# Expert gates as one product of 64 columns per token, both halves side by side, summed on VectorE

## The chip, the core and the metric

The kernel runs on one core of one Trainium2 chip. The time is the device time of one execution in microseconds (us); several executions are timed and the median counts. The engines are TensorE (PE in the rows; PEld is its weight load), VectorE (DVE), ScalarE (ACT), GpSimd (POOL) and the DMA queues. They run side by side and wait for each other through semaphores.

## What is computed

Two transformer blocks, each of two layers, over 256 tokens with 1024 features. The part that matters here is the mixture of 16384 experts at the end of each layer of the first block. For each token, 8 heads pick 16 experts each, with softmax gates; the reference, cut:

```python
experts = (e1 * N_KEYS + e2)                 # 128 chosen experts per token, e1 and e2 in 0..127
gates = jax.nn.softmax(sv, axis=-1)          # one gate for each of them
hid = jax.nn.gelu(jnp.einsum("td,tkd->tk", xi, u_tab[ei]))
out = jnp.einsum("tk,tkd->td", gi * hid, v_tab[ei])
```

The kernel gathers nothing: it computes the hidden value of every expert for every token, multiplies it by a gate that is zero for experts not chosen, and multiplies by the whole second table.

## The kernel before

**Phases.** The 128 values of `e2` are cut into four quarters of `EQ` = 32. For each layer the table `PHASES` gives the order: U0, U1, V0, U2, V1, U3, V2, V3. A U phase streams 32 tiles of the first table through TensorE (24 products of 256 columns per tile, fp32 split into a high and a low half) and ScalarE writes the gelu of each into `GH`. A V phase streams 32 tiles of the second table and accumulates in banks 4 to 7. Before a quarter's V phase its `GH` must be multiplied by the gates. Those of quarter 0 are made during U1, of quarter 1 during U2, of quarter 2 during U3, of quarter 3 during V2.

**A gate step.** A quarter has `GS` = 16 gate steps of `BT` = 16 tokens. For each, VectorE's `spread` builds one-hot matrices: `Aoh` (which `e1` each of a token's 128 choices has; L2081), `Boh` (which `e2`; L2084), and `Bg`, the one-hot times the gate, as two f16 parts whose sum is the gate (L2089, two instructions; they wait for `Boh` through the semaphore `b_hot`). TensorE's `gate` then makes, for each token, `Aoh` times part 0 plus `Aoh` times part 1, accumulated in PSUM: 32 products of 32 columns per step, into bank 2 or 3 in turn. VectorE's `gated` (L2099) multiplies `GH` by that bank. `Aoh` and `Bg` exist twice, so `spread` runs two steps ahead and waits for `g_mm`, the end of the product that read the same buffer.

**Order around it.** In U2, U3 and V2 a gate step stands ahead of every second tile; in U1, ahead of tiles in the pattern `GATED_U1`, which is three times "gate, tile, tile" and once "gate, tile", four times over, after 4 tiles without gates. All of U2, U3 and V2 but the last 8 tiles is a hardware loop on VectorE, with semaphore values in registers; U1 is written out. For each tile ScalarE casts the high half (`hi`, L1207) right after the gelu of the tile three before (L1436), and VectorE then makes the low half (`lo`, L1698), which TensorE needs for the last third of the tile. VectorE's order at a gate step is `gated`, `spread` for the step after next, then `lo`, and `lo` again for the next tile.

**Ends of phases.** A V phase begins when ScalarE's `h_high` (L1380) and VectorE's `h_low` (L2105) have split the first rows of the finished `GH`. ScalarE waits for that until the last gate step's multiply (`gm_ev`).

Of the kernel before, what the change touches and what calls it, by code (L numbers as in the profile page):

```python
# [12 lines left out]
ALU = mybir.AluOpType  # L13
# [7 lines left out]
T = 256  # L21
# [5 lines left out]
NQ = 4  # L27
EQ = NKEY // NQ
BT = 16
GS = T // BT  # L30
N_GATE = NQ * GS
R = 8
RAW, SPL = 4, 4
LEAD = 3
# [218 lines left out]
def after(eng, sem, value):  # L253

    if not isinstance(value, int) or value > 0:
        eng.wait_ge(sem, value)  # L256
# [17 lines left out]
def build(nc, wts, mod_d, cst_d, keys_d, mla_d, bias_d, x_d, ctx_d, out_d, stop_after=None):  # L274
    ctx = ExitStack()
    with ctx:
# [133 lines left out]
        mix2 = sq2  # L410
        HA4 = HA[:, :].rearrange("p (a c t) -> p a c t", a=2, c=C)
        MOD_TIMES = [(0, 1), (0, 5), (1, 1), (1, 5), (2, 1), (2, 5), (3, 0), (3, 2)]
        MOD_PEER = [("v", 0), ("v", 1), ("v", 3)]
        mod_in_peer = [HA4[:, i, 4:8, 0:T] for i in range(2)]
        mod_in_ffn = [arena[:, o:o + 4 * T].rearrange("p (a t) -> p a t", a=4)
# [127 lines left out]
        def _(pe):  # L543
# [133 lines left out]
            for l in range(L):  # L677
# [123 lines left out]
                for pi, (kind, q, qb) in enumerate(PHASES):  # L801
                    base = p0 + pi * EQ
                    after(pe, S("mod_out"), 3 * l + sum(p[0:2] in MOD_PEER for p in PHASES[:pi]))

                    def tile(s, it=0, kind=kind, q=q, base=base):

                        if kind == "u":
                            pe.wait_ge(S("h_ev"), NKEY * l + q * EQ + s + 1 + R * it)
                            feature_tile(base + s, bank[s % 2][:, 0:T], *Hx, it)
                            return  # L810
                        gh, gl = Hh[:, s % MV, 0:T], Hl[:, s % MV, 0:T]
                        w = high(base + s, it)
                        pe.wait_ge(S("mv_lo"), NKEY * l + q * EQ + s + 1 + R * it)
                        for g in (gh, gl):
                            for i in range(4):
                                mm(bank[4 + i][:, :], g[:, (i // 2) * P:(i // 2 + 1) * P], wide(w, i % 2), False, False)
                        w = rest(base + s, it)
                        for i in range(4):
                            m = mm(bank[4 + i][:, :], gh[:, (i // 2) * P:(i // 2 + 1) * P], wide(w, i % 2), False, False)
                        m.then_inc(S("tile_done"), 1)  # L820

                    def gate(s, it=0, qb=qb):

                        n = N_GATE * l + qb * GS + s + R // 2 * it
                        pe.wait_ge(S("a_ready"), n + 1)
                        pe.wait_ge(S("b_ready"), n + 1)
                        after(pe, S("gm_ev"), n - 1)
                        for i in range(BT):
                            for part in range(2):
                                m = mm(bank[2 + s % 2][:, i * EQ:(i + 1) * EQ], Aoh[s % 2][:, i // 2, :, i % 2],  # L830
                                       Bg[s % 2][:, part, i // 2, :, i % 2], part == 0, part == 1)
                        m.then_inc(S("g_mm"), 1)

                    if pi == 1:
                        for s in range(GATELESS):
                            tile(s)
                            if s != GATES_TURN:
                                continue
                            pe.wait_ge(S("gate_ready"), l + 1)
                            for tt in range(2):  # L840
                                for i in range(3):
                                    m = nc.tensor.transpose(bank[2 + tt][:, i * P:(i + 1) * P], gte[:, tt, i, :], ident)
                                m.then_inc(S("gt_mm"), 1)
                        pe.wait_ge(S("gt_ev"), 2 * (l + 1))
                        for i, what in enumerate(GATED_U1):
                            if what == "g":
                                gate(GATED_U1[:i].count("g"))
                            else:
                                tile(GATELESS + GATED_U1[:i].count("t"))
                        for i in range(4):  # L850
                            mm(bank[4 + i][:, :], zerob[:, 0:P], zerow, True, False)
                        continue

                    def body(it, tile=tile, gate=gate, qb=qb):
                        for s in range(R):
                            if qb is not None and s % 2 == 0:
                                gate(s // 2, it)
                            tile(s, it)

                    if l == L - 1 and pi == len(PHASES) - 1:  # L860
                        for it in range(EQ // R):
                            for s in range(R):
                                tile(s, it)
                                if it == EQ // R - 2 and s == 6:
                                    mod_fold(5)
                                if it == EQ // R - 1 and s == 0:
                                    mod_turn(5)
                                if it == EQ // R - 1 and s == 0:
                                    context_sums()
                                if it == EQ // R - 1 and s == 2:  # L870
                                    norm_spread("c0")
                        continue
                    if (kind, q) in MOD_PEER:
                        g = 3 * l + MOD_PEER.index((kind, q))

                        def mod_body(it, tile=tile, g=g):
                            for s in range(R):
                                tile(s, it)
                                if last(it) and s == 5:
                                    mod_fold(g)  # L880
                                if last(it) and s == 6:
                                    mod_turn(g)

                        steps(pe, EQ // R, False, mod_body, True)
                        continue
                    steps(pe, EQ // R, False, body)
# [760 lines left out]
        def _(dve):  # L1647
# [158 lines left out]
            for l in range(L):  # L1806
# [286 lines left out]
                def gated(it, s, qb):  # L2093

                    n = N_GATE * l + qb * GS + s + R // 2 * it
                    dve.wait_ge(S("g_mm"), n + 1)
                    at = bass.ds(it * (R // 2 * BT) + s * BT, BT)
                    g = GH[qb % 2][:, :, at]
                    v.tensor_tensor(g, g, bank[2 + s % 2][:, 0:BT * EQ].rearrange("p (t e) -> p e t", t=BT),  # L2099
                                    ALU.mult).then_inc(S("gm_ev"), 1)  # L2100

# [9 lines left out]
                for pi, (kind, q, qb) in enumerate(PHASES):  # L2111
# [13 lines left out]
                    if pi == 1:  # L2125
                        lo(base + GATELESS - 1 + LEAD)
                        for i, what in enumerate(GATED_U1):
                            n = GATED_U1[:i].count("g")
                            if what == "g":
                                gated(0, n, qb)  # L2130
                                if n + 2 < GS:
                                    spread(0, n + 2, qb)
                                if n + 1 == GS:
                                    following_low()
                            else:
                                lo(base + GATELESS + GATED_U1[:i].count("t") + LEAD)
                        continue

                    def body(it, kind=kind, q=q, qb=qb, base=base, mods={}):
                        for s in range(R):  # L2140
                            if kind == "v" and (s + 2 < R or not last(it)):
                                h_low(it, s + 2, q)
                            if mods and s and (it, s - 1) in mods:
                                mod_mac(mods[it, s - 1])
                            if qb is not None and s % 2 == 0:
                                gated(it, s // 2, qb)
                                if s + 4 < R or not last(it):
                                    spread(it, s // 2 + 2, qb)
                            if last(it) and s % 2 == 0 and s + 4 >= R and following[2] is not None:
                                spread(0, (s + 4 - R) // 2, following[2])  # L2150
                            if last(it) and s == R - 1:
                                following_low()
                            lo_next[0] = base + s + LEAD
                            lo(base + s + LEAD, it)
# [301 lines left out]
```

## Time and profile before

| | us |
|---|---|
| median of 2 timed runs | 3128.88 |
| lowest and highest | 3125.11, 3132.65 |
| the profiled execution's own time | 3134.55 |
| its span on the core, first to last instruction | 3132.7 |
| busy in the span: TensorE / VectorE / ScalarE | 3058.0 / 2271.7 / 1376.4 |

The profiled execution is 5.7 us above the median. A row of a timeline gives the start, the duration, the engine, the line, the operation with its output and input, the count, and in brackets the idle time ahead of it. Consecutive rows of one engine overlap by a little, since the next instruction starts before the one before has fully ended; the step from one start to the next is what an instruction costs its engine. TensorE's granted clock in the gate phases is 1.00 of 2.4 GHz.

### The profile page before, as it was taken

The page shows a single profiled execution, that of the slowest core. Times are in us where ns is not written, and L with a number is a line of the kernel's source. Part 1 is how long each engine was busy: PE and PEld are TensorE (multiplying, and loading weights), DVE is VectorE, ACT ScalarE, POOL GpSimd, SP SyncE. Part 2 cuts the span into 40 slices and gives each one's busy share as a digit, 9 for nine tenths or more (in the row PEclk, how much of TensorE's full clock was granted, in tenths as well). Part 3 has the DMA queues.
Part 4 walks back from the last instruction along what each step waited for, and adds up shares of the span by engine and source line. Part 5 has one row for each costly group of instructions (what it writes and reads, how often), then busy time and mean ns, then how long its engine had stood idle before and what let it go on. Part 6 is the DMA issues. An engine that isn't in the chain of part 4 may idle for free. (4 is left out here: it accounts for less than half of the span.)

```text
span 3132.7 us, 59178 instructions
## 1 busy us (share of the span) xinstructions
PE 3058.0 (98%) x22446; PEld 2675.2 (85%) x22446; DVE 2271.7 (73%) x3842; ACT 1376.4 (44%) x2167; POOL 248.3 (8%) x195
## 2 busy tenths in 40 slices
PE   8899999999999989999999999999999999999999
PEld 7699988989888869998998988776678877886999
DVE  7678877787887868887777798775547674576446
ACT  5445344443444544534344344444532223446444
POOL 0064000000000007200000000100001010001000
PEclk9999999999999999999999999999999999999999
DMA  4245555474555324546556456420026552232354
GB/s 166 84 139 195 169 200 203 157 247 157 164 181 208 128 75 155 201 163 226 178 181 224 158 168 207 162 88 21 1 74 209 188 197 85 86 109 88 128 182 155
DMA packets 131891, 478.44 MB, mean 153 GB/s; under 512 B 14592, under 2 KB 16640, under 8 KB 131328
## 3 DMA queue, kind: packets, MB, share of 16 engines
q1 hardware_dynamic: 115904, 416.72, 39.8%
q0 software_dynamic: 15808, 59.25, 5.8%
q8 instruction: 122, 2.00, 0.3%
q14 instruction: 57, 0.47, 0.1%
HBM read 474.87 MB, written 1.05 MB: 152 GB/s over the span
## 5 line engine op out<-in xcount | busy, mean ns | idle before, releaser
L1698 DVE TENSOR_TENSOR Wl<-ring,Wh 128x1024 fp32r<-128x1024 f32 x720 | 878.7, 1222 | 559.1 <-ACT Wh L1207 556.9
L545 PE MATMUL bank<-HR,Wh 128*128 128x256 f32 (+1 forms) x7488 | 1142.9, 303 | 6.6 <-DVE HR L1918 4.0
L1207 ACT CAST Wh<-ring 128x1024 fp32r<-128x1024 f32 x788 | 824.4, 1047 | 609.4 <-PE bank L545 608.7
L545 PEld LDWEIGHTS bank<-HR,Wh 128*128 128x128 f32 x7488 | 1011.9, 191 | 65.4 <-issue 13.8
L545 PE MATMUL bank<-HR,Wl 128*128 128x256 f32 (+1 forms) x3744 | 610.1, 299 | 10.1 <-DVE Wl L1698 10.1
L545 PE MATMUL bank<-Wh,HR 128*128 128x512 f32 x2304 | 577.1, 393 | 1.1 <-DVE HR L2105 0.8
L545 PEld LDWEIGHTS bank<-HR,Wl 128*128 128x128 f32 x3744 | 523.5, 191 | 34.0 <-DVE Wl L1698 11.6
L545 PEld LDWEIGHTS bank<-Wh,HR 128*128 128x128 f32 x2304 | 428.4, 188 | 96.2 <-issue 8.4
L545 PE MATMUL bank<-arena 128*128 128x32 f16 (+5 forms) x5128 | 310.3, 214 | 15.4 <-DVE arena L1877 6.2
L545 PE MATMUL bank<-Wl,HR 128*128 128x512 f32 x1152 | 306.0, 389 | 0.0
L1436 ACT ACTIVATE arena<-bank 128x256 f32 (+1 forms) x256 | 98.5, 385 | 470.3 <-PE bank L545 470.1
L545 PEld LDWEIGHTS bank<-arena 128*128 128x128 f16 (+3 forms) x5128 | 226.7, 113 | 86.2 <-issue 44.0
L545 PEld LDWEIGHTS bank<-Wl,HR 128*128 128x128 f32 x1152 | 216.2, 188 | 45.3
L2401 POOL TENSOR_TENSOR Wl<-ring,Wh 128x1024 fp32r<-128x1024 f32 x68 | 164.0, 2419 | 101.1 <-ACT Wh L1207 100.9
L2081 DVE TENSOR_TENSOR arena<-arena 128x2048 f16<-128x2048 f16 x128 | 155.9, 1218 | 0.1
L2410 POOL DMA_DIRECT2D HA<-mods x48 | 36.0, 750 | 1361.1 <-DVE arena L1672 1024.0
L545 PE MATMUL bank<-FR,Wh 128*128 128x512 f32 (+1 forms) x704 | 132.0, 340 | 8.1 <-DVE modv L1681 8.1
L545 PEld LDWEIGHTS bank<-FR,Wh 128*128 128x128 f32 x704 | 110.6, 192 | 23.0 <-DVE modv L1681 8.5
L1674 DVE SCALAR_TENSOR_TENSOR arena<-arena,csil 128x1024 f32<-128x1024 f32 x84 | 104.1, 1280 | 6.8 <-DMA arena<-mods 4.7
L2105 DVE TENSOR_TENSOR HR<-arena,HR 128x256 fp32r<-128x256 f32 x256 | 106.8, 420 | 1.1 <-ACT HR L1380 0.9
L1674 DVE SCALAR_TENSOR_TENSOR arena<-HA,csil,arena 128x1024 f32<-128x1024 f32 x84 | 107.1, 1316 | 0.0
L2089 DVE TENSOR_TENSOR arena<-arena 128x512 f16<-128x512 f16 x256 | 97.4, 421 | 12.2
(254 smaller groups left out, 2164.6 us busy)
## 6 DMA issues: line engine op xcount, KB each, us to landing
ring<-weights SPq DMA_DIRECT2D x788, 512.0 KB, 3.4
HA<-mods POOLq DMA_DIRECT2D x48, 512.0 KB, 4.1
arena<-mods POOLq DMA_DIRECT2D x48, 512.0 KB, 3.6
arena<-bias POOLq DMA_DIRECT2D x16, 256.0 KB, 3.2
arena<-keys POOLq DMA_DIRECT2D x2, 1024.0 KB, 5.3
arena<-mla POOLq DMA_DIRECT2D x1, 1536.0 KB, 6.6
X<-x SPq DMA_DIRECT2D x1, 1024.0 KB, 6.6
X<-context POOLq DMA_DIRECT2D x1, 1024.0 KB, 7.2
```

The costliest lines, as they stand in the source:

```text
L545: return nc.tensor.matmul(out, lhsT, rhs, start=first, stop=last)
L1207: nc.scalar.copy(Wh[:, i % SPL], ring[:, i % RAW]).then_inc(S("hi_done"), 1)
L1436: nc.scalar.activation(o, bank[s % 2][:, 0:T], ACT.Gelu_apprx_tanh).then_inc(S("h_ev"), 1)
L1674: m = v.scalar_tensor_tensor(out=out[:, j], in0=w, scalar=by, in1=out[:, j], op0=ALU.mult, op1=ALU.add)
L1698: v.tensor_tensor(Wl[:, i % SPL], ring[:, i % RAW], Wh[:, i % SPL], ALU.subtract).then_inc(S("lo_done"), 1)
L2081: v.tensor_tensor(Aoh[s % 2], pairs(if12h[:, 0, at]).broadcast_to([P, BT // 2, P, 2]), iotar.unsqueeze(1).broadcast_to([P, BT // 2, P, 2]) ...
L2089: m = v.tensor_tensor(Bg[s % 2][:, part], Boh[s % 2], pairs(gpart[:, part, at]).broadcast_to([P, BT // 2, EQ, 2]), ALU.mult)
L2105: v.tensor_tensor(Hl[:, s % MV, 0:T], GH[q % 2][:, bass.ds(it * R + s, 1), :] .rearrange("p o t -> p (o t)"), Hh[:, s % MV, 0:T], ALU.subt ...
L2401: nc.gpsimd.tensor_tensor(Wl[:, i % SPL], ring[:, i % RAW], Wh[:, i % SPL], ALU.subtract)\
L2410: pool.dma_start(mod_slot(n), mod_d[n].rearrange("p (a b) -> p a b", a=4)).then_inc(S(f"mod_in{n % 2}"), 16)
```

## The change

In U1, U2 and U3 a gate step makes one product of 64 columns for each token, with part 0 and part 1 of `Bg` side by side, so 16 products in place of 32. Eight tokens fill bank 2 and eight bank 3; both banks serve every step. VectorE then adds the two parts of each bank with a `tensor_reduce` over pairs (512 elements in, 256 out) into the new SBUF area `gate_sum`, signals `gs_ev`, waits for that itself, and multiplies `GH` by `gate_sum`. TensorE waits with the next step's products until `gs_ev` says that both banks have been read. `spread` of the step after next now stands ahead of `gated`. V2 keeps the old form, but its steps 0, 4, 8 and 12 wait for the multiply of the step directly before, not the one before that.

```diff
+N_SIDE = (NQ - 1) * GS
...
+        gate_sum = HA4[:, 1, 2:4, 0:T]
...
-                        after(pe, S("gm_ev"), n - 1)
+                        if kind == "u":
+                            after(pe, S("gs_ev"), N_SIDE * l + qb * GS + s + R // 2 * it)
+                            for i in range(BT):
+                                at = 2 * EQ * (i % (BT // 2))
+                                m = mm(bank[2 + i // (BT // 2)][:, at:at + 2 * EQ].rearrange("p (d e) -> p d e", d=2),
+                                       Aoh[s % 2][:, i // 2, :, i % 2], Bg[s % 2][:, :, i // 2, :, i % 2], True, True)
+                            m.then_inc(S("g_mm"), 1)
+                            return
+                        after(pe, S("gm_ev"), n - 1 if s else n)
...
+                    if qb < NQ - 1:
+                        i = N_SIDE * l + qb * GS + s + R // 2 * it
+                        after(dve, S("gm_ev"), n)
+                        for b in range(2):
+                            m = v.tensor_reduce(gate_sum[:, b, :], bank[2 + b][:, :].rearrange("p (t d e) -> p t e d", d=2, e=EQ), AXX, ALU.add)
+                        m.then_inc(S("gs_ev"), 1)
+                        dve.wait_ge(S("gs_ev"), i + 1)
+                        g = g.rearrange("p e (b t) -> p e b t", b=2)
+                        v.tensor_tensor(g, g, gate_sum.rearrange("p b (t e) -> p e b t", e=EQ), ALU.mult).then_inc(S("gm_ev"), 1)
+                        return
...
                             if what == "g":
-                                gated(0, n, qb)
                                 if n + 2 < GS:
                                     spread(0, n + 2, qb)
+                                gated(0, n, qb)
...
+                                if kind == "u" and (s + 4 < R or not last(it)):
+                                    spread(it, s // 2 + 2, qb)
                                 gated(it, s // 2, qb)
-                                if s + 4 < R or not last(it):
+                                if kind == "v" and (s + 4 < R or not last(it)):
                                     spread(it, s // 2 + 2, qb)
```

VectorE's order in U1 at the second gate step, before (line numbers of the kernel before; L1698 is `lo`):

```order
L2099 TENSOR_TENSOR arena<-arena,bank 128x32x16 [waits g_mm]
L2081 TENSOR_TENSOR arena<-arena 128x2048 [waits g_mm]
L2084 TENSOR_TENSOR arena<-arena 128x512
L2089 TENSOR_TENSOR arena<-arena 128x512 [waits b_hot]
L2089 TENSOR_TENSOR arena<-arena 128x512
L1698 TENSOR_TENSOR Wl<-ring,Wh 128x1024 [waits hi_done] x2
```

And the same place in the changed kernel, whose line numbers are 11 to 19 higher (L1709 is `lo`, L2092 to L2100 `spread`):

```order
L2092 TENSOR_TENSOR arena<-arena 128x2048 [waits g_mm]
L2095 TENSOR_TENSOR arena<-arena 128x512
L2100 TENSOR_TENSOR arena<-arena 128x512 [waits b_hot]
L2100 TENSOR_TENSOR arena<-arena 128x512
L2114 TENSOR_REDUCE HA<-bank 128x256 [waits gm_ev,g_mm]
L2114 TENSOR_REDUCE HA<-bank 128x256
L2118 TENSOR_TENSOR arena<-arena,HA 128x32x16 [waits gs_ev]
L1709 TENSOR_TENSOR Wl<-ring,Wh 128x1024 [waits hi_done] x2
```

The reading of PSUM moved from ahead of `spread` to behind it, and one instruction became three, the last of which waits for the two ahead of it.

TensorE at the third gate step of U1, before (the rows on `HR` are the tile's 24 products):

```order
L545 MATMUL bank<-arena 128x32 [waits gm_ev,b_ready,a_ready]
L545 MATMUL bank<-arena 128x32 x31
L545 MATMUL bank<-HR,Wh 128x256 [waits hi_done,h_ev]
L545 MATMUL bank<-HR,Wh 128x256 x15
L545 MATMUL bank<-HR,Wl 128x256 [waits lo_done]
L545 MATMUL bank<-HR,Wl 128x256 x7
```

And in the changed kernel:

```order
L548 MATMUL bank<-arena 128x64 [waits gs_ev,b_ready,a_ready]
L548 MATMUL bank<-arena 128x64 x15
L548 MATMUL bank<-HR,Wh 128x256 [waits hi_done,h_ev]
L548 MATMUL bank<-HR,Wh 128x256 x15
L548 MATMUL bank<-HR,Wl 128x256 [waits lo_done]
L548 MATMUL bank<-HR,Wl 128x256 x7
```

The place of the step among the tiles is the same; half of its products are gone, and its first waits for VectorE's reading of the step directly before (`gs_ev`) instead of the multiply of the step two before (`gm_ev`).

## Rows read from the trace of the kernel before

**Rows 1.** Windows, layer 0, U1 with gates, then U2: length, busy us, clock, DMA
```profile
330.37:425.94 95.57, 95.57 (x1191) 94.52 (x1189) 76.78 (x105) 38.06 (x60) 0.00 (x0) 1.00 0.50 162
...
515.60:622.10 106.50, 106.38 (x1280) 105.50 (x1276) 78.09 (x105) 41.71 (x65) 0.00 (x0) 1.00 0.46 153
```
**Rows 2.** Timeline of PE, U2, from one gate step to the next
```profile
561.98 0.97 PE L545 MATMUL bank<-arena 128*128 128x32 f16 x32
562.79 2.15 PE L545 MATMUL bank<-HR,Wh 128*128 128x256 f32 x16
564.78 1.12 PE L545 MATMUL bank<-HR,Wl 128*128 128x256 f32 x8
565.74 2.08 PE L545 MATMUL bank<-HR,Wh 128*128 128x256 f32 x16
...
568.62 0.97 PE L545 MATMUL bank<-arena 128*128 128x32 f16 x32
```
**Rows 3.** Timeline of DVE, U2, the same stretch
```profile
563.62 1.23 DVE L1698 TENSOR_TENSOR Wl<-ring,Wh 128x1024 fp32r<-128x1024 f32 x1 [1.33 <-ACT Wh L1207]
564.77 0.68 DVE L2099 TENSOR_TENSOR arena<-arena,bank 128x512 f32 x1
565.36 1.22 DVE L2081 TENSOR_TENSOR arena<-arena 128x2048 f16<-128x2048 f16 x1
566.50 0.42 DVE L2084 TENSOR_TENSOR arena<-arena 128x512 f16<-128x512 f16 x1
567.06 0.76 DVE L2089 TENSOR_TENSOR arena<-arena 128x512 f16<-128x512 f16 x2
567.74 1.22 DVE L1698 TENSOR_TENSOR Wl<-ring,Wh 128x1024 fp32r<-128x1024 f32 x1
570.26 1.23 DVE L1698 TENSOR_TENSOR Wl<-ring,Wh 128x1024 fp32r<-128x1024 f32 x1 [1.31 <-ACT Wh L1207]
```
**Rows 4.** Timeline of ACT, U2, the same stretch
```profile
562.27 0.38 ACT L1436 ACTIVATE arena<-bank 128x256 f32 x1 [1.55 <-PE bank L545]
562.55 1.04 ACT L1207 CAST Wh<-ring 128x1024 fp32r<-128x1024 f32 x1
```
**Rows 5.** Timeline of DVE, U1, start of `spread` and what follows it
```profile
353.73 1.22 DVE L2081 TENSOR_TENSOR arena<-arena 128x2048 f16<-128x2048 f16 x1
...
355.99 1.22 DVE L1698 TENSOR_TENSOR Wl<-ring,Wh 128x1024 fp32r<-128x1024 f32 x1
```
**Rows 6.** Lines of DVE by form: count, busy us, mean ns of one
```profile
L2291 DVE TENSOR_REDUCE col<-bank 128x1 f32<-128x512 f32 x24 | 15.8, 685 | 11.2 <-PE bank L545 11.2
...
L1776 DVE TENSOR_TENSOR HR<-arena,HR 128x512 fp32r<-128x512 f32 x16 | 11.0, 685 | 0.3
...
L2058 DVE TENSOR_REDUCE arena<-arena 128x16 f32<-128x256 f32 x2 | 0.8, 415 | 0.0
```
**Rows 7.** Timeline of DVE, second block, two reductions in a row
```profile
2201.74 1.28 DVE L2291 TENSOR_REDUCE col<-bank 128x1 f32<-128x512 f32 x2
```
**Rows 8.** Timeline of PE, last gate step of U1 and start of V0
```profile
421.49 0.97 PE L545 MATMUL bank<-arena 128*128 128x32 f16 x32
...
425.94 2.19 PE L545 MATMUL bank<-Wh,HR 128*128 128x512 f32 x8
```
**Rows 9.** Timeline of DVE, the same stretch
```profile
424.18 0.68 DVE L2099 TENSOR_TENSOR arena<-arena,bank 128x512 f32<-128x512 f32 x1
425.33 0.76 DVE L2105 TENSOR_TENSOR HR<-arena,HR 128x256 fp32r<-128x256 f32 x2 [0.47 <-ACT HR L1380]
```
**Rows 10.** Timeline of PE, start of V2 (first tile, second gate step)
```profile
818.74 2.09 PE L545 MATMUL bank<-Wh,HR 128*128 128x512 f32 x8
...
824.30 0.96 PE L545 MATMUL bank<-arena 128*128 128x32 f16 x32
```
**Rows 11.** Timeline of DVE, start of V2 (first `h_low`, first gate multiply)
```profile
817.97 0.75 DVE L2105 TENSOR_TENSOR HR<-arena,HR 128x256 fp32r<-128x256 f32 x2
...
820.95 0.68 DVE L2099 TENSOR_TENSOR arena<-arena,bank 128x512 f32 x1
```

More of the change, by code:

```diff
@@ L820, in tile, with gate @@
                         m.then_inc(S("tile_done"), 1)
-                    def gate(s, it=0, qb=qb):
+                    def gate(s, it=0, qb=qb, kind=kind):
                         n = N_GATE * l + qb * GS + s + R // 2 * it
```

## The prediction, made before the changed kernel was run

> **What bounds the kernel now.** I read the windows of the phases first, then the timelines of the three engines over one gate step, then the lines that price operations like the new ones. In U1 and U2 TensorE is busy for all of the stretch (95.57 of 95.57 us, 106.38 of 106.50) at granted clock 1.00, its 2.4 GHz level; VectorE is busy for 76.78 and 78.09 [rows 1]. So TensorE sets the pace here, and the question is how close VectorE stands behind it. In U2 a step repeats every 6.64 us (561.98 to 568.62): 0.81 for the gate product, 2.95 and 2.88 for two tiles [rows 2]. In the same 6.64 VectorE idles only ahead of the second `lo`, which would have started at 567.74 + 1.14 = 568.88 and starts at 570.26, when ScalarE's cast arrives [rows 3]. That is 1.38 of slack and 5.26 of work. ScalarE is not near a limit: gelu and cast take 0.28 + 1.04 per tile [rows 4].
>
> **TensorE's gain.** 32 products of 32 columns take 0.81, 25 ns each; 8 products of 256 columns take 0.96 (564.78 to 565.74), 120 ns each [rows 2]. No row has 64 columns in f16. Bounds: 25 ns, no dearer than 32 columns (0.41 a step), and 50 ns, no gain (0.81). The line through both points gives 25 + 32/224 * 95 = 39 ns, 0.62 a step; I take that, 0.19 us saved in each of 96 steps, 18 us if TensorE alone decided.
> The Trainium skill (TensorE: Matmul & The Clock Gate, Wait — 56ns, not 53.3ns?) gives warm products N/2.4 + 2.5 ns and a floor of about 25 ns between starts, which the 32-column row meets; at 64 columns that is an estimated 29 ns, 0.47 a step, and would make my sum some 5 us smaller.
>
> **VectorE's bill.** Removed: one multiply from PSUM, 0.59 (564.77 to 565.36) [rows 3]. Added, all on one engine:
> - Two reductions of 512 PSUM elements. Two in a row take 1.28, the second's whole 0.685 included [rows 6, 7], so 0.60 each. Those rows write one number; mine write 256. A reduction of 256 into 16 takes 0.415 [rows 6], no more than the elementwise 0.42 over 256 [rows 9], so groups look free. Lower bound: two elements a cycle, 0.33. Upper: one more cycle per output, (0.685 - 0.415)/256 = 1.05 ns each, 0.27 more, 0.87. I take 0.60, since the row with groups shows no surcharge.
> - A multiply with both inputs in SBUF. 512 such elements last 0.685 [rows 6], as the one from PSUM does, so 0.60.
> - VectorE's wait for its own `gs_ev`. The model is `Boh`, whose successor waits for it: it lasts 0.42 and the next starts 0.56 after it, 0.14 past its end, where an unheld successor starts 0.08 to 0.09 ahead of the end (563.62 + 1.23 against 564.77) [rows 3]. That is 0.23 in the loop. In U1, where the wait values are constants, all of `spread` takes 2.26 (353.73 to 355.99) [rows 5] against 2.38 (565.36 to 567.74) [rows 3], so there it is 0.11. Bounds: 0, and 0.4 if the extra waits on register values add a second gap.
> Behind this wait stand the multiply and the next `lo`. The other new wait of VectorE (`gm_ev`) is for its own multiply one step back, long done.
> Sum: 1.20 + 0.23 + 0.60 - 0.59 = 1.44 us more per step in U2 and U3, 1.32 in U1. VectorE's slack was 1.38.
> The Trainium skill (VectorE: DVE Perf Modes, The perf-mode tier table) says that `tensor_reduce` has only a one-element-per-cycle program and advises keeping it off hot paths; the 0.685 for 512 agrees, and with two elements a cycle the sum would fall to about zero (below).
>
> **Where it ends: U2, U3.** VectorE's step becomes 5.26 + 1.44 = 6.70; TensorE's 6.64 - 0.19 = 6.45. VectorE becomes the pace, 0.06 above today. About 11 of a phase's 16 steps (the loop, after the first) pay that, +0.7; the last four, outside the loop or without `spread`, go at TensorE's pace, -0.8. So about -0.2 for a phase, -0.4 per layer.
>
> **U1.** Here the new wait on `gs_ev` binds. VectorE reaches its gate work 2.79 after a step's products start (561.98 to 564.77), because the `lo` ahead waits for the tile just ended, its gelu and its cast [rows 2 to 4]. Then come `spread` 2.26, the reductions 1.20 and about 0.1 until the result is written: the next step's products cannot start before 6.35 after this one's. With two tiles between steps TensorE needs 6.45 anyway and gains 0.19 on each of 12 gaps, -2.3. But after every fourth step only one tile follows, and the gap of 0.81 + 2.95 = 3.76 becomes 6.35: +2.59, three times, +7.8. What waits behind the stalled step are the tiles, and with them gelu, cast and `lo`, so nobody catches up. U1: +5.5 per layer. Against VectorE's total there, 7 `lo` of 1.14 and 4 steps of 2.26 + 0.59 + 1.32, that is 24.7 in a group of 7 tiles, the chain's 3 * 6.45 + 6.35 = 25.7 is longer, so the chain decides.
>
> **The ends.** U1 to V0: the last gate multiply starts at 424.18, the first `h_low` at 425.33 and it ends at 425.75; V0's products start at 425.94, 4.45 after the last step's [rows 8, 9]. With 1.32 more ahead of the multiply's end, `h_low` ends at 427.07 and V0 starts at about 427.1: +1.2. U3 to V2: first `h_low` ends at 817.97 + 0.42 = 818.39, V2 starts at 818.74 [rows 10, 11]; 1.3 to 1.4 later on VectorE leaves about +1.2 of stall. V2's stronger wait costs nothing: the multiply of its step 0 starts at 820.95 and ends at 821.63, while the next step starts at 824.30 [rows 10, 11]; if VectorE were over 2.6 us later there it would show, and with the lag of 1.2 it isn't. At V2's step 0 it falls together with the stall already counted.
>
> **Sum.** Per layer +5.5 - 0.4 + 1.2 + 1.2 = +7.5; two layers +15. The profiled execution would go from 3134.55 to 3150; it lies 5.7 above the median, so on the median 3128.88 + 15 = **3144**.
>
> **Rivals.**
> 1. *TensorE keeps the pace, faster.* Place: U2, U3. It decides if VectorE's step falls below 6.45, that is if the two reductions cost under 0.95 together. For: nothing in the rows but the unknown inner pair; against: 0.685 for 512. With 0.33 each and TensorE at 0.47 a step (0.34 saved): U2 and U3 -10.2, U1 12 * -0.34 + 3 * (5.81 - 3.76) = +2.1, ends about +1, so -7 a layer, 3115. With TensorE at 0.62 the same reductions give -1 to -2 in all: no change, 3127.
> 2. *Reductions over pairs cost more.* At 0.87 each a loop step is 7.24: +0.6 for 13 steps, +7.8 per phase; U1's chain 6.89: 3 * 3.13 + 12 * 0.25 = +12.4; ends +3.4. That is +31 a layer, 3192. At 0.70, +0.2 a step, it is about a third of the way, 3160.
> 3. *The wait on its own result is dearer in the loop* (0.4): +0.17 for 11 steps of four phases, +7.5, 3152. On the same side: 64 columns cost 50 ns and TensorE gains nothing; then the terms of -0.19 fall away, 12 steps of U1 and about 8 of U2 and U3, +3.8 a layer, 3152.
> 4. *The stall in U1 doesn't come*, if VectorE works ahead of what I read (its `lo` need not wait for the cast). Against: `lo` idles until ACT in every step [rows 3]. It would leave the sum at -2.3 - 0.4 + 2.4 a layer, no change, 3128.
>
> **How the numbers follow.** Forecast with its small variants (3133 to 3156): 0.60. Rival 1 with its weak form: 0.10, a third of it at 3115. Rival 2: 0.15, of that 0.04 near or beyond 3192. Rival 3 beyond 3156, several small things adding up: 0.10. Rival 4: 0.05. The predicted time is the forecast's, 3144. The range from 3122 to 3172 leaves out the strong form of rival 1 and the upper half of rival 2, about 0.12 in all. A measurement of this kernel tells about 2% (63 us) from no change: faster by that would be under 3066, beyond even 18 us of TensorE's gain, 0.01; slower needs over 3191, the far end of rival 2, 0.04; within 2%, 0.95.
>
> **What would show it.** Right: steps in U2 about 6.70 apart and VectorE without idle time there; one-tile gaps of U1 near 6.35 with TensorE waiting for VectorE's `HA`; reductions of 0.685 with 0.60 from start to start; 64-column products in about 0.62 a step; V0 and V2 each entered about 1.2 later; V1, V2's inside and V3 unchanged. Wrong: reductions over 0.75, steps of U2 at 6.45 or less, one-tile gaps below 5, or a time outside the range with the same clock.

## The result, and the profile after

The changed kernel takes **3182.42 us** (median of 2 runs, 3180.09 to 3184.75) against 3128.88 before. The ratio on record is **1.0182**, 95% interval 1.0166 to 1.0198; these two medians alone give 1.0171, and later medians of the kernel before are a little lower, 3125.76 and 3126.35. It is slower by some 54 us, above the range of the prediction (3122 to 3172). The direction was right, VectorE's bill and the stall in U1; the size was not.

The profiled execution lies at 3180.09 us, span 3178.3. Part 1 of its page, busy time by engine: VectorE has 2431.3 us of work, and TensorE's busy share is 96%, so the page as a whole looks like a kernel that TensorE bounds.

```profile
PE 3038.1 (96%) x20910; PEld 2646.8 (83%) x20910; DVE 2431.3 (76%) x4034; ACT 1376.5 (43%) x2167; POOL 248.5 (8%) x195
```

The windows of the same two stretches as [rows 1] say otherwise (length, busy us of PE, PEld, DVE, ACT, POOL, granted clock, DMA share, GB/s). First U1 from its first gate step to V0, then U2 from its first gate step to V1:

```profile
328.13:438.60 110.47, 96.57 (x934) 93.81 (x932) 103.41 (x137) 37.94 (x60) 0.00 (x0) 0.95 0.44 144
528.01:639.00 110.99, 103.31 (x1026) 100.69 (x1025) 104.38 (x137) 41.98 (x65) 0.00 (x0) 1.00 0.45 147
```

U1 went from 95.57 to 110.47 us. TensorE, which had no idle time there, now idles for 13.9 us of it and VectorE is busy for 94%. In U2 TensorE idles for 7.7 us. VectorE has become the pace in both. Why its step is longer than forecast stands in its own timeline of one step of U2 (start, us, instruction, idle before and what ended it; L2114 are the reductions, L2118 the multiply, L1709 `lo`, L2092 to L2100 `spread`), the answer to [rows 3]:

```profile
582.21 1.28 DVE L2114 TENSOR_REDUCE HA<-bank 128x256 f32<-128x512 f32 x2
583.64 1.12 DVE L2118 TENSOR_TENSOR arena<-arena,HA 128x512 f32 x1
584.68 2.34 DVE L1709 TENSOR_TENSOR Wl<-ring,Wh 128x1024 fp32r<-128x1024 f32 x2
586.95 1.21 DVE L2092 TENSOR_TENSOR arena<-arena 128x2048 f16<-128x2048 f16 x1
588.09 0.41 DVE L2095 TENSOR_TENSOR arena<-arena 128x512 f16<-128x512 f16 x1
588.64 0.76 DVE L2100 TENSOR_TENSOR arena<-arena 128x512 f16<-128x512 f16 x2
589.32 1.28 DVE L2114 TENSOR_REDUCE HA<-bank 128x256 f32<-128x512 f32 x2
```

From start to start: reductions and the wait for their signal 1.43 (582.21 to 583.64), multiply **1.04** (to 584.68), two `lo` 2.27, `spread` 2.37, together 7.11, without a gap. The prediction had 1.43, 0.60, 2.29 and 2.38, together 6.70. The whole difference is the multiply. The lines by form (count, busy us, mean ns of one) say the same of all 96 steps, whose multiplies stand in two rows of 48:

```profile
L2114 DVE TENSOR_REDUCE HA<-bank 128x256 f32<-128x512 f32 x192 | 123.1, 683 | 0.0
L2118 DVE TENSOR_TENSOR arena<-arena,HA 128x512 f32 x48 | 54.1, 1128 | 6.8
L2118 DVE TENSOR_TENSOR arena<-arena,HA 128x512 f32<-128x512 f32 x48 | 53.9, 1123 | 1.7
```

TensorE in the same stretch, the answer to [rows 2]:

```profile
583.55 0.65 PE L548 MATMUL bank<-arena 128*128 128x64 f16 x16 [0.57 <-DVE HA L2114]
584.04 2.15 PE L548 MATMUL bank<-HR,Wh 128*128 128x256 f32 x16
...
590.75 0.64 PE L548 MATMUL bank<-arena 128*128 128x64 f16 x16 [0.72 <-DVE HA L2114]
```

The products of a step take 0.49 (583.55 to 584.04), and each step waits 0.6 to 0.7 for the reductions (`HA` is the memory in which `gate_sum` lies). In U1, the one-tile gap (from the start of a step to that of the next, with one tile between them) and the first gap behind it:

```profile
349.13 0.64 PE L548 MATMUL bank<-arena 128*128 128x64 f16 x16 [0.44 <-DVE HA L2114]
...
356.05 0.65 PE L548 MATMUL bank<-arena 128*128 128x64 f16 x16 [3.33 <-DVE HA L2114]
356.53 3.12 PE L548 MATMUL bank<-HR,Wh 128*128 128x256 f32 x16
...
363.86 0.65 PE L548 MATMUL bank<-arena 128*128 128x64 f16 x16
```

The one-tile gap is 6.92 (349.13 to 356.05), where it was 3.76. The next gap is 7.81 (to 363.86), though no instruction waits in it: 16 products on `Wh` take 3.12, where they take 2.15 in U2 above. The windows around it have the granted clock (columns as in the windows above: it is the third figure from the end); the last row belongs to the entry of V2:

```profile
352.00:356.00 4.00, 0.72 (x7) 0.52 (x5) 3.93 (x8) 1.32 (x2) 0.00 (x0) 1.00 0.74 245
356.00:360.00 4.00, 3.95 (x35) 3.98 (x36) 3.96 (x5) 0.00 (x0) 0.00 (x0) 0.67 0.22 44
360.00:364.00 4.00, 4.00 (x36) 3.96 (x36) 3.92 (x6) 1.33 (x2) 0.00 (x0) 0.91 0.30 111
...
844.00:848.00 4.00, 4.00 (x11) 3.04 (x10) 3.86 (x8) 0.00 (x0) 0.00 (x0) 0.50 0.68 238
```

So TensorE stood still for 3.33 us, and ran part of the next 8 us at its lower level, 1.2 GHz (a clock of 0.50; the windows of 0.67 and 0.91 mix the two levels). The same happens at the entry of V2, where it waits 2.70 us for `h_low` (L2126) and the 8 products on `Wh` behind the wait then last 3.78, where they lasted 2.09 before [rows 10]:

```profile
842.64 3.78 PE L548 MATMUL bank<-Wh,HR 128*128 128x512 f32 x8 [2.70 <-DVE HR L2126]
...
851.15 0.97 PE L548 MATMUL bank<-arena 128*128 128x32 f16 x32
```

VectorE works through the group of four steps (349.13 to 377.24) almost without a break: its only idle time there is 1.56 us, for a cast that comes late behind the late tile (timeline of VectorE):

```profile
365.51 1.23 DVE L1709 TENSOR_TENSOR Wl<-ring,Wh 128x1024 fp32r<-128x1024 f32 x1 [1.56 <-ACT Wh L1218]
```

Of TensorE's waits (total us, times, longest) those for `HA` are new:

```profile
PE bank L548 <- DVE HA L2114: 54.0, 64, 3.3
```

The stretches of layer 0, from the starts in the timelines of TensorE (the two kernels in the last columns are experiments, below):

| stretch, us | before | changed | e1 | e8 |
|---|---|---|---|---|
| U1, first gate step to V0 | 95.6 | 110.5 | 105.7 | 91.8 |
| U2, first gate step to V1 | 106.7 | 111.0 | 105.6 | 101.4 |
| U3, first gate step to V2's second | 112.8 | 122.8 | 113.3 | 108.3 |
| sum against before | | +29.2 | +9.5 | -13.5 |

The change costs 29.2 here and as much in the second layer, where the stretch from U1's first gate step to V2's second goes from 493.9 to 522.8. From the last of these steps to the end the changed kernel needs 1299.7 us and the profiled execution of before 1308.6; the experiments on the changed kernel all need 1299 to 1302, so that these 9 us belong to that one execution of before, which lay 5.7 over its median.

### The profile page after: what moved, and what is told of

Same layout as the page of the kernel before. It is cut to its first block and busy times, and to the rows that moved or that the text cites. A ratio compares the mean times of both kernels' runs of the same rounds, so it can differ in the third digit from the quotient of the medians.

```text
span 3178.3 us, 56417 instructions
## 1 busy us (share of the span) xinstructions
PE 3038.1 (96%) x20910; PEld 2646.8 (83%) x20910; DVE 2431.3 (76%) x4034; ACT 1376.5 (43%) x2167; POOL 248.5 (8%) x195
## 5 line engine op out<-in xcount | busy, mean ns | idle before, releaser
L1709 DVE TENSOR_TENSOR Wl<-ring,Wh 128x1024 fp32r<-128x1024 f32 x720 | 872.9, 1222 | 442.4 <-ACT Wh L1218 440.1
L548 PE MATMUL bank<-HR,Wl 128*128 128x256 f32 (+1 forms) x3744 | 611.3, 300 | 10.1 <-DVE Wl L1709 10.1
L548 PE MATMUL bank<-arena 128*128 128x64 f16 (+10 forms) x3592 | 277.7, 236 | 69.7 <-DVE HA L2114 54.0
L548 PEld LDWEIGHTS bank<-arena 128*128 128x128 f16 (+4 forms) x3592 | 194.7, 120 | 149.9 <-issue 83.8
L2092 DVE TENSOR_TENSOR arena<-arena 128x2048 f16<-128x2048 f16 x128 | 156.2, 1220 | 7.1 <-PE bank L548 7.0
L2114 DVE TENSOR_REDUCE HA<-bank 128x256 f32<-128x512 f32 x192 | 123.1, 683 | 0.0
L2118 DVE TENSOR_TENSOR arena<-arena,HA 128x512 f32<-128x512 f32 (+1 forms) x96 | 108.0, 1125 | 8.5
L2126 DVE TENSOR_TENSOR HR<-arena,HR 128x256 fp32r<-128x256 f32 x256 | 107.0, 421 | 1.1 <-ACT HR L1391 0.9
```

The lines of the kernel that those rows point to most:

```text
L548: return nc.tensor.matmul(out, lhsT, rhs, start=first, stop=last)
L1709: v.tensor_tensor(Wl[:, i % SPL], ring[:, i % RAW], Wh[:, i % SPL], ALU.subtract).then_inc(S("lo_done"), 1)
L2092: v.tensor_tensor(Aoh[s % 2], pairs(if12h[:, 0, at]).broadcast_to([P, BT // 2, P, 2]), iotar.unsqueeze(1).broadcast_to([P, BT // 2, P, 2]) ...
L2114: m = v.tensor_reduce(gate_sum[:, b, :], bank[2 + b][:, :].rearrange("p (t d e) -> p t e d", d=2, e=EQ), AXX, ALU.add)
L2118: v.tensor_tensor(g, g, gate_sum.rearrange("p b (t e) -> p e b t", e=EQ), ALU.mult).then_inc(S("gm_ev"), 1)
L2126: v.tensor_tensor(Hl[:, s % MV, 0:T], GH[q % 2][:, bass.ds(it * R + s, 1), :] .rearrange("p o t -> p (o t)"), Hh[:, s % MV, 0:T], ALU.subt ...
```

## The experiments

Times are medians; a ratio is against runs of the kernel before on the same chip, with its 95% interval. For the slow multiply two theories stood at the start. *Stride*: it reads `gate_sum` with neighbours 128 bytes apart. *Operands*: two inputs in SBUF, one of them in the area `HA`, or the four-dimensional pattern make it slow. (SBUF is the memory on the core in which `GH` and `gate_sum` lie, PSUM that of the banks into which TensorE writes.) For the stall in U1 there were two more: *chain*, the length of the path from TensorE's products to the sums, and *total*, the whole of VectorE's work.

**e1_runs: the same instructions, `gate_sum` laid out so that the multiply reads 8 neighbours.** The reductions sort their sums by expert instead of by token; what is moved is the unevenness, from SBUF's read into PSUM's.

```diff
-v.tensor_reduce(gate_sum[:, b, :],
-                bank[2 + b][:, :].rearrange("p (t d e) -> p t e d", d=2, e=EQ), AXX, ALU.add)
+v.tensor_reduce(gate_sum[:, b, :].rearrange("p (e t) -> p e t", e=EQ),
+                bank[2 + b][:, :].rearrange("p (t d e) -> p e t d", d=2, e=EQ), AXX, ALU.add)
-v.tensor_tensor(g, g, gate_sum.rearrange("p b (t e) -> p e b t", e=EQ), ALU.mult)
+v.tensor_tensor(g, g, gate_sum.rearrange("p b (e t) -> p e b t", e=EQ), ALU.mult)
```

> The changed kernel with one thing different: the reductions walk PSUM in the order expert, token, half, and lay the sums down so that the 8 tokens of an expert are neighbours; the multiply then reads runs of 8 neighbouring floats in place of floats 128 bytes apart. In the changed kernel's trace the multiply takes 1.125 us, 0.44 more than the 0.68 of the old one. Theory A (reading SBUF at a 128-byte stride costs a second cycle per element): the multiply falls to 0.68 to 0.72, VectorE's step in U2 from 7.10 to about 6.65, the time from 3182 to 3137 to 3147, near the forecast of 3144. Theory B (two SBUF inputs of which one lies in the HR area, or the four-dimensional pattern, make it slow): the multiply stays at 1.1, the time at 3182.

Measured: 3145.61 us, ratio 1.0061 (1.0039 to 1.0082). The lines by form, then TensorE in U2 and in U1:

```profile
L2114 DVE TENSOR_REDUCE HA<-bank 128x256 f32<-128x512 f32 x192 | 122.9, 681 | 0.0
L2118 DVE TENSOR_TENSOR arena<-arena,HA 128x512 f32<-128x512 f32 x48 | 33.2, 692 | 1.7
```
```profile
347.20 0.65 PE L548 MATMUL bank<-arena 128*128 128x64 f16 x16
...
353.65 0.64 PE L548 MATMUL bank<-arena 128*128 128x64 f16 x16 [2.86 <-DVE HA L2114]
...
581.83 0.64 PE L548 MATMUL bank<-arena 128*128 128x64 f16 x16 [0.27 <-DVE HA L2114]
588.50 0.64 PE L548 MATMUL bank<-arena 128*128 128x64 f16 x16 [0.21 <-DVE HA L2114]
```

The multiply falls from 1128 to 692 ns, the reductions stay at 681 though they now read PSUM unevenly, a step of U2 takes 6.67 (predicted 6.70) and the one-tile gap 6.45 (predicted 6.35). The kernel is 0.61% slower than before, some 20 us, where the prediction's sum was +15. The layout of one 512-element operand is worth 1.2% of the kernel, 34 us by the two differences and 37 by the two medians. *Stride* stands; *operands* falls, since the inputs, their areas and the four dimensions are the same.

**e4_strides: the price by itself.** Ahead of the kernel before, 512 products (f32, everything in SBUF), three times each, with one thing changed at a time. It says nothing of the kernel's time; only the durations count.

```diff
+def by(st, at=0):      # every st-th number
+    return sm[:, at:at + 512 * st].rearrange("p (a c) -> p a c", c=st)[:, :, 0]
+def runs(w, at=0):     # w neighbours of every 16
+    return sm[:, at:at + 512 // w * 16].rearrange("p (a c) -> p a c", c=16)[:, :, 0:w]
+for _ in range(3):
+    seq(v.tensor_tensor(o0, d0, by(4), ALU.mult))
```

> The kernel before with a block of VectorE multiplies of 512 floats on zeros put ahead of everything, three of each kind: second input at strides 1, 2, 3, 4, 8 and 16 floats, first input at 16, both apart, output at 4 and 16, runs of 2, 4 and 8 neighbours every 16 floats, a copy from stride 16, and a reduction over pairs from SBUF. Only these durations count. Theory A: strides 8 and 16 of an input take about 1.1 to 1.2 us, stride 1 and runs of 8 about 0.69; the threshold is between, at 16 bytes if two elements must share 16 bytes (strides 1 to 3 and runs of 2 fast, stride 4 slow). Theory B: all inputs about 0.69.

Measured, from its timeline of VectorE (the rows are in the order of the table below: neighbours, every 2nd, 3rd, 4th and 16th number, runs of 2):

```profile
18.12 2.14 DVE L1804 TENSOR_TENSOR arena<-arena 128x512 f32<-128x512 f32 x3
20.29 2.15 DVE L1806 TENSOR_TENSOR arena<-arena 128x512 f32<-128x512 f32 x3
22.47 2.60 DVE L1808 TENSOR_TENSOR arena<-arena 128x512 f32<-128x512 f32 x3
25.10 3.25 DVE L1810 TENSOR_TENSOR arena<-arena 128x512 f32<-128x512 f32 x3
...
31.72 3.12 DVE L1814 TENSOR_TENSOR arena<-arena 128x512 f32<-128x512 f32 x3
...
47.69 2.15 DVE L1824 TENSOR_TENSOR arena<-arena 128x512 f32<-128x512 f32 x3
```

| operand laid apart | median ns of one |
|---|---|
| none | 691 |
| second input: every 2nd, 3rd, 4th, 8th, 16th number | 692, 840, 1060, 1077, 1019 |
| first input: every 16th | 1014 |
| both inputs: every 14th and 16th | 1036 |
| output: every 4th, 16th | 1066, 1017 |
| second input: runs of 2, 4, 8 in every 16 numbers | 693, 693, 693 |
| copy from every 16th | 597 |
| reduction over pairs, 512 to 256 | 686 |

Two numbers within 16 bytes cost nothing extra, and one number in each 16 bytes or more costs 0.32 to 0.39 us per 512; two such operands cost no more than one. The Trainium skill (SBUF — State Buffer, Door 1: The DMA port swizzle) says that SBUF has lines of 16 bytes, that two hits to a line are needed for the full rate, and that each access that crosses to a new line pays. Every row of the multiply agrees, the middle one at every 3rd number too, where only some neighbours share a line. The Trainium skill's "4 fp32" in the same place, as the stride that is free, does not if it means every 4th number, which took 1060. The copy has no row with neighbours beside it. In the kernel the multiply takes more than in these rows, 1.12 us.

**e2_swrite: the same read, but the reductions write unevenly.** `gate_sum` is stored by expert as in e1, and the reductions read PSUM in the changed kernel's order, so that they write with neighbours 32 bytes apart.

```diff
-v.tensor_reduce(gate_sum[:, b, :].rearrange("p (e t) -> p e t", e=EQ),
-                bank[2 + b][:, :].rearrange("p (t d e) -> p e t d", d=2, e=EQ), AXX, ALU.add)
+v.tensor_reduce(gate_sum[:, b, :].rearrange("p (e t) -> p t e", e=EQ),
+                bank[2 + b][:, :].rearrange("p (t d e) -> p t e d", d=2, e=EQ), AXX, ALU.add)
```

> As e1_runs, but the reductions walk PSUM as in the changed kernel and write their sums 32 bytes apart; the multiply reads runs of 8. In e4_strides a multiply that writes at strides of 16 and 64 bytes takes 1.07 and 1.02 us in place of 0.69. If a strided write costs a reduction as much, its two take 0.3 us more each and the time is 3180 or more. If not, because a reduction over pairs writes only every second cycle, they stay at 0.68 and the time is that of e1_runs, 3146.

Measured: 3146.16 us, ratio 1.0062 (1.0047 to 1.0078), the same as e1, and the reductions take 684 ns:

```profile
L2114 DVE TENSOR_REDUCE HA<-bank 128x256 f32<-128x512 f32 x192 | 123.2, 684 | 0.0
```

An elementwise output laid apart costs as much as an input (1066 above), the output of a reduction over pairs nothing. It writes 256 numbers in the time in which the other writes 512; that this is the reason fits, but no run here changes only that.

**e7_pe: TensorE's side alone.** VectorE multiplies straight from the banks, as two multiplies of 256 elements, in the old order; the second half of each gate (part 1) is left out of the result. TensorE waits for the multiply of the step directly before.

```diff
-after(pe, S("gs_ev"), N_SIDE * l + qb * GS + s + R // 2 * it)
+after(pe, S("gm_ev"), n)
...
+    h = g[:, :, b * (BT // 2):(b + 1) * (BT // 2)]
+    m = v.tensor_tensor(h, h, bank[2 + b][:, :].rearrange("p (t d e) -> p d e t", d=2, e=EQ)[:, 0], ALU.mult)
```

> TensorE's side alone: 16 products of 64 columns per step, but VectorE multiplies straight from both banks by the first half only, two multiplies of 256, in the old order ahead of spread; the second half is left out of the result. VectorE's bill grows by under 0.1 us a step. TensorE's product falls from 0.81 to 0.47 in the changed kernel's trace, 0.34 in 96 steps, 33 us. If nothing else binds: 3096 to 3100. If the wait on the step directly before still costs in the one-tile gaps of U1 (VectorE reaches its gate work 2.8 us after a step's start, the gap needs 3.4): up to 5 us less gained, 3100 to 3108. Under the reading that TensorE's gain is worth less than 0.2 a step (my forecast's 0.62): 3110 or more.

Measured: 3097.67 us, ratio 0.9906 (0.9885 to 0.9928). Steps of U2 are 6.32 apart (577.45 to 583.77), one-tile gaps 3.68:

```profile
577.45 0.65 PE L548 MATMUL bank<-arena 128*128 128x64 f16 x16
...
583.77 0.65 PE L548 MATMUL bank<-arena 128*128 128x64 f16 x16
```

The wider product is worth 28 us where VectorE does not get in its way; 96 steps of 6.64 - 6.32 make 31. So the change as made pays some 82 us on VectorE's side, the falls of the clock that follow from it included, to gain 28.

**e5_order and e6_both: VectorE's order.** In e5 the reductions stand ahead of `spread` and only the multiply behind it; the slow read is kept. e6 adds e1's layout.

```diff
+sums(it, s // 2, qb)          # the two reductions, then gs_ev
 if kind == "u" and (s + 4 < R or not last(it)):
     spread(it, s // 2 + 2, qb)
 gated(it, s // 2, qb)         # wait for gs_ev, multiply
```

> The changed kernel with the reductions moved ahead of spread, and only the multiply left behind it: the sums stand 2.3 us earlier, and VectorE's wait for them is covered by spread; the slow multiply stays. If the wait of TensorE on the sums binds in U1 by its length (theory chain), the one-tile gaps of U1 fall from 6.9 to under 5, and the time to 3150 to 3160. If VectorE's total of work alone decides (theory total), only the hidden wait of 0.1 to 0.2 per step is won, 10 to 20 us, 3162 to 3172, and the groups of 7 tiles in U1 stay near their 26 us.

> Runs of 8 neighbours (as in e1_runs, multiply 0.692 us) and the reductions ahead of spread (as in e5_order) together. VectorE's step in U2: 5.26 + 1.20 + 0.60 - 0.59 = 6.47, without the wait for its own sums, against TensorE's 6.64 - 0.34 = 6.30 and 6.64 before; U1's one-tile gap: 2.79 + 1.20 + 0.1 = 4.1 in place of 6.45 in e1_runs. If these two terms are what is left of the loss in e1_runs (+20), the time goes below the kernel before by 8 to 16 us, 3110 to 3118. If VectorE's total of work in the U phases is all that counts and the order is worth only the wait of 0.1 to 0.2 a step, 3126 to 3135.

Measured: e5 3153.99 us, ratio 1.009 (1.0068 to 1.0112); e6 3115.37 us, ratio 0.9966 (0.9954 to 0.9979). VectorE in a step of U2 of e5 (L2111 are now the reductions, L2123 the multiply):

```profile
577.20 1.28 DVE L2111 TENSOR_REDUCE HA<-bank 128x256 f32<-128x512 f32 x2
578.39 1.22 DVE L2092 TENSOR_TENSOR arena<-arena 128x2048 f16<-128x2048 f16 x1
...
580.77 1.10 DVE L2123 TENSOR_TENSOR arena<-arena,HA 128x512 f32 x1
...
584.06 1.28 DVE L2111 TENSOR_REDUCE HA<-bank 128x256 f32<-128x512 f32 x2
```

With `spread` between them the reductions' signal is long there when the multiply needs it: a step is 6.86 (577.20 to 584.06) against 7.11, and the 0.25 is VectorE's wait for its own result. In U1 a group of four steps takes 25.87 (378.42 to 404.29) against 28.1 in the changed kernel. VectorE has no idle time in it any more, so its work alone sets the length: 26.5 by the sum below, less four waits of 0.12.

```profile
378.42 0.64 PE L548 MATMUL bank<-arena 128*128 128x64 f16 x16 [1.83 <-DVE HA L2111]
...
404.29 1.01 PE L548 MATMUL bank<-arena 128*128 128x64 f16 x16 [3.16 <-DVE HA L2111]
```

The time of e5 lies in the range of *chain*, but its sign did not come: the one-tile gaps are 6.24, 5.43 and 6.75, not under 5. Groups near 26 us are the sign of *total*, whose range was missed; the idle time of 1.56 us a group, gone too, was not in it. e5 alone decides for neither.

Order gains 0.9% with either layout (1.0182 to 1.009, 1.0061 to 0.9966), the layout 1.2% in either order: the two causes add up. e6 is faster than before, though less so in U1 than expected: its one-tile gaps are 4.94 to 5.25, not 4.1, since VectorE is busy with two `lo` (348.58 to 350.86) when the products are done, and its step of 6.45 (568.92 to 575.37) falls 0.13 behind TensorE's 6.32 each time, until V2 starts 10.1 us after the last step, where the clock falls too (0.83 for 812 to 816 us).

**e8_act: ScalarE shares the sums.** As e6, but ScalarE copies part 1 of the banks to SBUF, and VectorE adds it to part 0 from PSUM, two instructions of 256 elements. ScalarE's U1, a loop so far, is written out for this.

```diff
+# ScalarE, ahead of the step's first gelu
+act.wait_ge(S("g_mm"), N_GATE * l + qb * GS + s + R // 2 * it + 1)
+for b in range(2):
+    m = nc.scalar.copy(gate_half[:, b, :]..., bank[2 + b][:, :]...[:, 1])
+m.then_inc(S("gc_ev"), 1)
...
-v.tensor_reduce(...)                                        # VectorE, 512 elements
+v.tensor_tensor(gate_sum..., bank[2 + b]...[:, 0], gate_half..., ALU.add)   # 256
```

> As e6_both, but ScalarE copies the second half of both banks to SBUF (two copies of 256, about 0.7 us a step, between its gelus and casts), and VectorE adds that to the first half from PSUM, two adds of 256 at 0.33 in place of two reductions at 0.60. VectorE's step: 5.26 + 0.66 + 0.60 - 0.59 = 5.93, below TensorE's 6.30, so TensorE sets the pace again and most of the 0.34 in 96 steps is gained: 3096 to 3102, like e7_pe (3098), which left the second half out. If ScalarE's copy comes late (it stands behind the cast of the tile before) and TensorE waits for it: over 3110.

Measured: 3097.62 us, ratio 0.9908 (0.9893 to 0.9923), 28.7 us faster than before and as fast as e7, though nothing is left out. VectorE and then ScalarE in U2 (L2135 are the sums, L1442 the copies), and TensorE at a one-tile gap of U1:

```profile
569.32 1.23 DVE L1731 TENSOR_TENSOR Wl<-ring,Wh 128x1024 fp32r<-128x1024 f32 x1 [0.32 <-ACT Wh L1219]
570.46 0.75 DVE L2135 TENSOR_TENSOR HA<-bank,HA 128x256 f32<-128x256 f32 x2
```
```profile
569.18 0.65 ACT L1442 COPY HA<-bank 128x256 f32<-128x256 f32 x2
571.40 0.38 ACT L1465 ACTIVATE arena<-bank 128x256 f32 x1 [1.57 <-PE bank L549]
```
```profile
348.59 0.65 PE L549 MATMUL bank<-arena 128*128 128x64 f16 x16
...
352.17 0.64 PE L549 MATMUL bank<-arena 128*128 128x64 f16 x16
```

The sums cost VectorE 0.66 from start to start (570.46 to the next row at 571.12) in place of 1.20, the copies lie in ScalarE's idle time, and VectorE idles again for 0.32 per step. Steps are 6.32 apart and one-tile gaps 3.58 (348.59 to 352.17). TensorE waits for no sum any more.

## Why the prediction was wrong

**The step that failed** is the term "A multiply with both inputs in SBUF. 512 such elements last 0.685 [rows 6], as the one from PSUM does, so 0.60". It measured 1.04 from start to start in U2, 0.44 more per step. The row it was taken from reads neighbours; mine reads every 32nd number. The prediction bounded the reductions and the wait from both sides, but gave this term no bounds: a row of the same operation, size and type, both inputs in SBUF, was taken for its price. The multiply before the change has the same uneven pattern, `"p (t e) -> p e t"`, and takes 0.68 [rows 3]; but that one reads PSUM. e1 takes the unevenness away and comes near the forecast, 3145.61 to 3144; e4 shows the price alone. How near is in part luck. In layer 0 of e1, U1 with the entry of V0 is 3.4 us above the forecast, 3.0 of it from the clock (below). U2 and U3 with the entry of V2 are 1.4 under it, which fits TensorE's products, cheaper than forecast.

With this term at 1.04, the prediction's own working gives: VectorE's step 7.14 (measured 7.11) and with it 0.50 above 6.64 in about 11 steps of U2 and of U3, +5.5 a phase less 0.8 for the steps at TensorE's pace, +4.7 (measured in U2 +4.3). In U1 a group of four steps needs on VectorE 24.7 + 4 * 0.44 = 26.5, above the chain's 25.7: there too VectorE's total decides, not the chain, against 3 * 6.65 + 3.76 = 23.7 before. Measured are 28.1 (349.13 to 377.24), the 26.5 and the 1.56 of idle time above.

**The clock was not in the forecast at all.** Behind the one-tile stalls of U1 the changed kernel has gaps of 7.81, 7.83 and 7.65. In e1 the three stalls of layer 0 are 2.86, 2.87 and 2.87 us; behind the first the gap is 6.32 and the granted clock 1.00 (352 to 356 us), behind the others the gaps are 7.81 and 7.82 and the clock falls, to 0.59 for 380 to 384:

```profile
352.00:356.00 4.00, 2.35 (x31) 2.38 (x32) 3.97 (x6) 0.26 (x1) 0.00 (x0) 1.00 0.35 116
...
380.00:384.00 4.00, 4.00 (x23) 4.00 (x23) 3.97 (x7) 0.00 (x0) 0.00 (x0) 0.59 0.40 131
```

In e6 the stalls of U1 in layer 0 are 1.35 to 1.64 us, the clock stays at 1.00 behind them, and the gaps are 6.31 to 6.32. So a fall costs about 1.5 us of TensorE's time in these gaps; the dearest, in the second layer of e5, made one of 8.94 (1367.35 to 1376.29), 2.6 more. The length of the wait alone does not decide. In e2, at the entry of V2, the clock falls behind a wait of 1.43 us, where it stays up behind one of 1.41 in e1:

```profile
826.97 2.92 PE L548 MATMUL bank<-Wh,HR 128*128 128x512 f32 x8 [1.43 <-DVE HR L2126]
...
828.00:832.00 4.00, 4.00 (x12) 3.14 (x11) 3.86 (x8) 0.40 (x1) 0.00 (x0) 0.57 0.68 244
```

e1's two in layer 0 are 3.0 of the 3.4 us by which its U1 (+10.1) exceeds the forecast's +6.7. In the changed kernel the gap behind is 6.49, shorter than the 6.9 around it, because VectorE works on meanwhile: part of the loss hides behind VectorE's pace. At the entry of V2 nothing hides it: 842.64 to 851.15 is 8.51 where 818.74 to 824.30 was 5.56, 2.95 us, and nearly as much in the second layer (8.41, 1870.16 to 1878.57).

Point by point, against what the runs showed:

- *TensorE's product*, 0.62 a step: 0.47 to 0.49, 30 ns per product. The line from 32 columns (25 ns) to 256 (120) was wrong: the one through 64 (30) and 256 would give 15 at 32, so the three prices do not lie on one line. The Trainium skill (TensorE: Matmul & The Clock Gate, Wait — 56ns, not 53.3ns?) gives N/2.4 + 2.5 ns, an estimated 29 at 64 columns. This row agrees; the prediction named that figure and did not take it.
- *Reductions*, 0.60 each, bounds 0.33 and 0.87: 683 ns, 0.60 from start to start (in e5 two in 1.19). Right; rival 2 (dearer pairs), whose time was nearest, has nothing behind it.
- *VectorE's wait for itself*, 0.23 in the loop and 0.11 in U1: 583.64 - 582.21 - 1.20 = 0.23, and e5's 0.25. In U1 the multiply starts 1.32 after the reductions do, so 0.12. Right.
- *VectorE's step*, 6.70: 7.11, and 6.67 in e1. Right but for the multiply.
- *The stall in U1*, one-tile gaps of 6.35: 6.92, and 6.45 in e1. The mechanism was right, three times a layer; rival 4 (no stall) is out, since TensorE waits 3.33 for `HA`.
- *Two-tile gaps of U1*, 0.19 shorter each: 6.9 against 6.65, longer. In e1 they are 6.46 without a fall of the clock, as forecast.
- *U1 to V0*, +1.2: 6.0 against 4.45, and 5.64 in e1, +1.2. *U3 to V2*: +1.2 in e1 (8.71 against 7.46); in the changed kernel 10.0, with 2.95 of clock behind it.

What stays open: why of waits of the same length some leave the clock at the upper level and some don't (2.86 and 2.87 us in e1; 1.41 in e1 and 1.43 in e2). No run changes the length of the stall alone.

## What to carry to other kernels

Price an elementwise instruction by the pattern of each SBUF operand, not by operation, size and type: if its innermost step is 16 bytes or more, 512 numbers cost 1.01 to 1.13 us here and not 0.69. Let the producer sort the data, here a reduction, which took 681 to 684 ns in all three orders of reading PSUM and writing SBUF that were tried. When a result is split into several instructions on one engine, put other work between the producer and the consumer, and put what another engine waits for ahead of it. And where a new stall of about 3 us stands in front of TensorE, add what its clock may then cost, here 1.5 to 2.95 us.

## What the hardware showed beyond this

- VectorE in SBUF: two f32 numbers in 16 bytes are free (692 and 693 ns), one costs 1014 to 1077; two such operands cost no more than one (1036).
- VectorE from PSUM: 32 numbers apart costs nothing, neither in the old multiply (0.68) nor in e1's reductions (681).
- A reduction over pairs takes 683 ns for 512 numbers from PSUM and 686 from SBUF, and may write 32 bytes apart for nothing (684).
- After a wait of 3.33 us TensorE's granted clock was 0.67 over the next 4 us, after one of 2.70 it came to 0.50, the level of 1.2 GHz. After the waits of 1.35 to 1.83 in U1 (layer 0 of e5 and e6) it stayed at 1.00, after one of 1.43 at the entry of V2 (e2) it fell to 0.57. A product of 64 columns with its own weights takes 30 ns.
